# First expert pass without loops, and another order of loads and turns at the start of a two-layer decoder step

**Profile.** The page is one execution under the profiler, slowest core; times in us unless marked ns, Lnnn a source line. Parts: engine busy times, 40 slices in busy tenths (PEclk is TensorE's granted clock), DMA queues, the critical chain, the costliest instruction groups (busy, mean ns, idle before and its releaser), DMA issues.

```text
span 1852.2 us, 25117 instructions
## 1 busy us (share of the span) xinstructions
PE 1746.4 (94%) x9587; PEld 1485.3 (80%) x9587; DVE 1403.6 (76%) x1639; ACT 1077.6 (58%) x1047; POOL 79.3 (4%) x86
## 2 busy tenths in 40 slices
PE   5998989999999989988999999999989999999996
PEld 4997739999999878476888877888878888888875
DVE  5656665665577956646888977988878889888896
ACT  2544444443445445335777766777767777777774
POOL 0000010000000000100000000000000010000000
PEclk8999879999999989688999999999999999999998
DMA  8654654555652345635999998999989999999993
GB/s 255 219 191 160 223 187 161 182 177 168 215 189 92 102 156 186 263 104 207 376 360 380 384 363 319 374 374 382 370 313 374 366 383 374 374 383 370 377 385 113
DMA packets 285928, 506.07 MB, mean 273 GB/s; under 512 B 8144, under 2 KB 100304, under 8 KB 285258
## 3 DMA queue, kind: packets, MB, share of 16 engines
q1 hardware_dynamic: 271946, 449.59, 69.2%
q0 software_dynamic: 13856, 54.75, 7.9%
HBM read 491.93 MB, written 13.33 MB: 273 GB/s over the span
## 4 chain that ended last, share of the span: by engine, by line
PE 87%; DVE 5%; DMA 3%; ACT 2%; issue 2%; SPq 0%; DVEq 0%; ACTq 0%; POOLq 0%
PE bank L1020 16%; PE bank L1022 16%; PE bank L1021 16%; PE bank L662 9%; PE bank L663 8%; PE bank L664 8%; PE bank L686 3%; PE bank L727 2%; PE bank L678 2%; PE bank L805 1%; PE bank L830 1%; DMA raw<-in_w_xk 1%; DVE wlo L1870 1%; PE bank L655 1%; PE bank L657 1%
## 5 line engine op out<-in xcount | busy, mean ns | idle before, releaser
L1870 DVE TENSOR_TENSOR wlo<-raw,whi 128x2048 fp32r<-128x2048 f32 x333 | 761.6, 2288 | 110.6 <-ACT whi L1337 110.4
L1337 ACT ACTIVATE whi<-raw 128x2048 fp32r<-128x2048 f32 x333 | 638.3, 1917 | 225.2 <-PE bank L1022 225.2
L1020 PE MATMUL bank<-whi,xeh 128*128 128x512 f32 x896 | 362.2, 404 | 12.2 <-DVE wlo L1870 11.6
L1022 PE MATMUL bank<-whi,xel 128*128 128x512 f32 x896 | 354.6, 396 | 0.0
L1021 PE MATMUL bank<-wlo,xeh 128*128 128x512 f32 x896 | 352.5, 393 | 0.0
L662 PE MATMUL bank<-xh,whi 128*128 128x264 f32 (+1 forms) x1056 | 308.4, 292 | 19.0 <-DVE xl L1506 8.0
L1435 DVE TENSOR_TENSOR wlo<-raw,whi 128x2048 fp32r<-128x2048 f32 (+1 forms) x93 | 210.9, 2268 | 145.6 <-ACT whi L1084 145.2
L663 PE MATMUL bank<-xl,whi 128*128 128x264 f32 (+1 forms) x1056 | 304.1, 288 | 0.0
L664 PE MATMUL bank<-xh,wlo 128*128 128x264 f32 (+1 forms) x1056 | 303.7, 288 | 0.0
L1084 ACT ACTIVATE whi<-raw 128x2048 fp32r<-128x2048 f32 (+1 forms) x93 | 175.6, 1890 | 178.8 <-PE bank L664 164.9
L662 PEld LDWEIGHTS bank<-xh,whi 128*128 128x128 f32 x1056 | 204.0, 193 | 20.8 <-issue 16.3
(11 more groups left out here) (314 smaller groups left out, 1878.9 us busy)
## 6 DMA issues: line engine op xcount, KB each, us to landing
raw<-in_moe_w_gate SPq DMA_DIRECT2D x112, 1024.0 KB, 6.2
raw<-in_moe_w_up SPq DMA_DIRECT2D x112, 1024.0 KB, 6.5
raw<-in_moe_w_down SPq DMA_DIRECT2D x112, 1024.0 KB, 6.3
kv<-in_cache_mem_k POOLq DMA_DIRECT2D x16, 1024.0 KB, 5.5
raw<-in_b_w_pw SPq DMA_DIRECT2D x12, 1024.0 KB, 5.4
raw<-in_ffn_w_gate SPq DMA_DIRECT2D x11, 1024.0 KB, 5.3
raw<-in_ffn_w_up SPq DMA_DIRECT2D x11, 1024.0 KB, 5.3
raw<-in_w_xk SPq DMA_DIRECT2D x8, 1024.0 KB, 10.9
```

Of the source, the lines that this page charges most:

```text
L1020: pe.matmul(y[:, :], x_hi, w_hi, start=starts, stop=False)
L1022: mm = pe.matmul(y[:, :], x_lo, w_hi, start=False, stop=stops)
L1337: act.activation(whi[:, n % SPLIT, :], raw[:, n % RAW, :], ACT.Copy).then_inc(hi_done, 1)
L1870: dve.tensor_tensor(wlo[:, n % SPLIT, :], raw[:, n % RAW, :], whi[:, n % SPLIT, :].bitcast(F32), ALU.subtract).then_inc(lo_done, 1)
```

**Starting point.**

| | us |
|---|---|
| median of 3 runs | 1848.44 |
| lowest, highest | 1844.55, 1849.54 |
| profiled execution | 1853.98 |
| its span | 1852.2 |

**Computes.**

```python
for i in range(DEPTH):                       # memory keys and values, 256 memory tokens
    mn = rmsnorm(mem_prompt, norm_mem[i])    # x * rsqrt(mean(x*x) + eps) * g
    k, v = mn @ w_xk[i], mn @ w_xv[i]        # both are outputs

def trunk(x, mem_k, mem_v, conv_buf, ...):
    for i in range(2):
        hn = rmsnorm(h, norm_mix[i])
        h = h + (gmlp_mixer if i == 0 else conformer_conv)(hn, ...)
        h = h + cross_attention(rmsnorm(h, norm_xattn[i]), mem_k[i], mem_v[i], w_xq[i], w_xo[i])
        hn = rmsnorm(h, norm_ffn[i])
        h = h + (swiglu if i == 0 else moe_swiglu)(hn, ...)
    return rmsnorm(h, norm_final)

def moe_swiglu(h, ...):                      # 8 experts, the top 2 of each token, inner width 3584
    for e in range(8):
        out = out + gates[..., e:e + 1] * swiglu(h, w_gate[e], w_up[e], w_down[e])
```

**Modification.** PE, ACT, DVE and SP run the experts of pass 0 as straight code. The memory tokens come in two halves with a semaphore each; two weight pieces are issued before x. The rows are loaded by ACT's queue as 352 runs of 512 bytes, (row, block of 128 features), and three transposes turn them; the copy to `vecs` sorts them. The memory tokens are multiplied with `spread`, the unit matrix scaled by the reciprocal roots, which turns and scales them in one product. `mh` and `ml` read the banks; ACT copies `memT`, after split 1. The scaling of `wr` stands behind the values' pieces, its load behind the mask of `wsT`; `bsb` also waits for x.

```diff
-    rows = at("rows", [NV, D], F32, e_off + 37376)
+    rows = at("rows", [P, 3, P], F32, e_off + 37376)
+    spread = at("spread", [P, 2, P], F32, e_off + 45568)
...
     def _(sp):
-        sp.dma_start(mem_in[:, :, :], a["mem_prompt"][0].rearrange("(m p) d -> p m d", p=P)).then_inc(ld_mem, 16)
-        for v0, n, name in ((V_MIX, 2, "norm_mix"), ...
-            sp.dma_start(rows[v0:v0 + n, :], a[name]).then_inc(ld_rows, 16)
-        sp.dma_start(rows[V_DW:NV, :], a["b_w_dw"][0]).then_inc(ld_rows, 16)
-        (x_in, samples, ws_in)
+        for m in range(2):
+            sp.dma_start(mem_in[:, m, :], a["mem_prompt"][0, m * P:(m + 1) * P, :]).then_inc(ld_mem[m], 16)
         for n, (w, k0, nk, c0, _, _) in enumerate(PIECES):
+            if n == 2:
+                (x_in, samples, ws_in)
...
-            with sp.Fori(0, EXPERTS - 1) as e:
-                for i, (de, p) in enumerate(TURN):
-                    load(ps, e, i, de, p)
+            if isinstance(ps, int) and ps == 0:
+                for e in range(EXPERTS - 1):
+                    for i, (de, p) in enumerate(TURN):
+                        load(ps, e, i, de, p)
+            else:
+                (the loop)
...
     def _(pool):
-        pool.dma_start(wr[:, :, :], a["moe_w_router"][0].rearrange("(t p) n -> p t n", p=P)).then_inc(ld_wr, 16)
+        pool.wait_ge(ld_x, 32)
         pool.wait_ge(*job_out("vec"))
         pool.dma_start(bsb[:, :, :], a["a_b_s"].to_broadcast([P, KT, P])).then_inc(ld_misc, 16)
...  (after the mask of wsT)
+        pool.dma_start(wr[:, :, :], a["moe_w_router"][0].rearrange("(t p) n -> p t n", p=P)).then_inc(ld_wr, 16)
...
     def _(pe):
-        pe.wait_ge(ld_rows, 160)
+        pe.wait_ge(ld_rows, 16 * 12)
         y = aux("vec")
-        for k in range(KT):
-            mm = turn(y[:, k * NV:(k + 1) * NV], rows[:, k * P:(k + 1) * P], NV)
+        for t in range(3):
+            n_rows = min(P, NV * KT - t * P)
+            mm = turn(y[:, t * P:t * P + n_rows], rows[0:n_rows, t, :], n_rows)
...  (for each block k of features and half m)
-                    mm = turn(y[:, kk * MEM + m * P:kk * MEM + (m + 1) * P], mem_in[:, m, k * P:(k + 1) * P], P)
+                    mm = pe.matmul(y[:, kk * MEM + m * P:kk * MEM + (m + 1) * P], mem_in[:, m, k * P:(k + 1) * P],
+                                   spread[:, m, :], start=(kk == 0 and m == 0), stop=True, skip_group_check=True)
...  (PE; ACT and DVE likewise)
+            if isinstance(ps, int) and ps == 0:
+                for e in range(EXPERTS - 1):
+                    expert(ps, e, e % 2)
+            else:
+                (the loop over q and expert 6)
...
     def _(act):
+        for v0, n, name in ((V_MEM, 2, "norm_mem"), (V_MIX, 2, "norm_mix"), ... nine names
+            act.dma_start(rows[v0 * KT:(v0 + n) * KT, 0, :], a[name].rearrange("v (k p) -> (v k) p", p=P)).then_inc(ld_rows, 16)
+        for t in range(3):
+            j0, j1 = max(0, 16 * t - V_DW), min(TAPS, 16 * (t + 1) - V_DW)
+            r = (V_DW + j0 - 16 * t) * KT
+            act.dma_start(rows[r:r + (j1 - j0) * KT, t, :], a["b_w_dw"][0, j0:j1, :].rearrange("v (k p) -> (v k) p", p=P)).then_inc(ld_rows, 16)
         (root of the memory tokens)
         split(0)
-        memory_hi(0, mh)
-        for n in range(1, SPLIT):
-            split(n)
+        act.wait_ge(*job_out("vec"))
+        for k in range(KT):
+            act.wait_ge(aux_ready, AUX["mem_t"] + k // 2 + 1)
+            act.activation(mh[:, k, :], job_bank("mem_t", k // 2)[:, (k % 2) * MEM:(k % 2 + 1) * MEM], ACT.Copy,
+                           scale=vecs[:, k, V_MEM:V_MEM + 1]).then_inc(mh_done, 1)
+        split(1)
+        for j in range(4):
+            act.wait_ge(m_done, 2 * j + 2)
+            job_copy("mem_t", j, memT[:, 2 * j:2 * j + 2, :].rearrange("p k m -> p (k m)"))
+        split(2)
...
     def _(dve):
-        dve.wait_ge(ld_mem, 16)
         for m in range(2):
+            dve.wait_ge(ld_mem[m], 16)
             (sum of squares of half m)
...
         for m in range(2):
-            dve.tensor_scalar(mem_in[:, m, :], mem_in[:, m, :], small[:, 6 + m:7 + m], None, ALU.mult).then_inc(mem_n, 1)
-        job_copy("vec", 0, vecs[:, :, :].rearrange("p k v -> p (k v)"), P, KT * NV)
-        for j in range(4):
-            job_copy("mem_t", j, memT[:, 2 * j:2 * j + 2, :].rearrange("p k m -> p (k m)"))
+            dve.tensor_scalar(spread[:, m, :], ident[:, :], small[:, 6 + m:7 + m], None, ALU.mult).then_inc(mem_n, 1)
+        dve.wait_ge(aux_ready, AUX["vec"] + 1)
+        dve.tensor_copy(vecs[:, :, :].rearrange("p k v -> p v k"), job_bank("vec")[:, 0:NV * KT].rearrange("p (v k) -> p v k", k=KT))
         split(0)
-        memory_lo(0, mh, ml, m_done)
+        for k in range(KT):
+            dve.wait_ge(mh_done, 2 * (k // 2) + 2)
+            (ml[:, k, :] = bank * vecs[:, k, V_MEM] - mh[:, k, :], then_inc(m_done, 1))
         split(1)
         (x to hT, its square, ws_0)
-        dve.wait_ge(ld_wr, 16)
-        dve.tensor_tensor(wr[:, :, :], ...)
         split(2)
         pieces("k0", 4, to_sbuf(kT, 0))
         rms_feed("mix0", "rms_mix0", V_MIX)
         pieces("v0", 4)
+        dve.wait_ge(ld_wr, 16)
+        dve.tensor_tensor(wr[:, :, :], ...)
```

More of the change, by code:

```diff
@@ L310, in build_step @@
         sem(n) for n in ("x_done", "xn_done", "xh_done", "xoh_done", "osh_done", "mh_done", "m_done", "sq_done"))
-    consts, ld_mem, ld_x, ld_rows, ld_ws, ld_misc, ld_state, ld_wr, ld_grow = (
-        sem(n) for n in ("consts", "ld_mem", "ld_x", "ld_rows", "ld_ws", "ld_misc", "ld_state", "ld_wr", "ld_grow"))
+    consts, ld_x, ld_rows, ld_ws, ld_misc, ld_state, ld_wr, ld_grow = (
+        sem(n) for n in ("consts", "ld_x", "ld_rows", "ld_ws", "ld_misc", "ld_state", "ld_wr", "ld_grow"))
+    ld_mem = [sem(f"ld_mem{m}") for m in range(2)]
     kv_in = [sem(f"kv{i}_in") for i in range(3)]
@@ L417, in _ @@
     def _(sp):
-        sp.dma_start(mem_in[:, :, :], a["mem_prompt"][0].rearrange("(m p) d -> p m d", p=P)).then_inc(ld_mem, 16)
-        for v0, n, name in ((V_MIX, 2, "norm_mix"), (V_XATT, 2, "norm_xattn"), (V_FFN, 2, "norm_ffn"), (V_MEM, 2, "norm_mem"),
-                            (V_ALNG, 1, "a_ln_g"), (V_ALNB, 1, "a_ln_b"), (V_BDW, 1, "b_b_dw"), (V_BLNG, 1, "b_ln_g"),
-                            (V_BLNB, 1, "b_ln_b")):
-            sp.dma_start(rows[v0:v0 + n, :], a[name]).then_inc(ld_rows, 16)
-        sp.dma_start(rows[V_DW:NV, :], a["b_w_dw"][0]).then_inc(ld_rows, 16)
-        sp.dma_start(x_in[:, 0:2, :], a["x_prompt"][0].rearrange("(m p) d -> p m d", p=P)).then_inc(ld_x, 16)
-        sp.dma_start(x_in[0:TS, 2, :], a["x_sample"].rearrange("b s d -> (b s) d")).then_inc(ld_x, 16)
-        sp.dma_start(ws_in[:, :, :], a["a_w_s"][0].rearrange("g t s -> t g s")).then_inc(ld_ws, 16)
+        for m in range(2):
+            sp.dma_start(mem_in[:, m, :], a["mem_prompt"][0, m * P:(m + 1) * P, :]).then_inc(ld_mem[m], 16)
         for n, (w, k0, nk, c0, _, _) in enumerate(PIECES):
+            if n == 2:
+                sp.dma_start(x_in[:, 0:2, :], a["x_prompt"][0].rearrange("(m p) d -> p m d", p=P)).then_inc(ld_x, 16)
+                sp.dma_start(x_in[0:TS, 2, :], a["x_sample"].rearrange("b s d -> (b s) d")).then_inc(ld_x, 16)
+                sp.dma_start(ws_in[:, :, :], a["a_w_s"][0].rearrange("g t s -> t g s")).then_inc(ld_ws, 16)
             if n >= RAW:
@@ L441, in run_pass @@
                 load(ps, 0, p - OPEN, 0, p)
-            with sp.Fori(0, EXPERTS - 1) as e:
-                for i, (de, p) in enumerate(TURN):
-                    load(ps, e, i, de, p)
+            if isinstance(ps, int) and ps == 0:
[3 more added lines that the diff above has]
+            else:
+                with sp.Fori(0, EXPERTS - 1) as e:
+                    for i, (de, p) in enumerate(TURN):
+                        load(ps, e, i, de, p)
         def end_pass(ps):
@@ L1052, in run_pass @@
                 piece(ps, 0, p - OPEN, 0, p, 0)
[L1053 to L1056, removed]
+            if isinstance(ps, int) and ps == 0:
+                for e in range(EXPERTS - 1):
+                    expert(ps, e, e % 2)
+            else:
+                with pe.Fori(0, EXPERTS // 2 - 1) as q:
+                    expert(ps, 2 * q, 0)
+                    expert(ps, 2 * q + 1, 1)
+                expert(ps, EXPERTS - 2, 0)
         for name, j in (("yb", 1), ("yb", 2), ("pos", 0)):
@@ L1132, in memory_hi @@
                     .then_inc(mh_done, 1)
+        for v0, n, name in ((V_MEM, 2, "norm_mem"), (V_MIX, 2, "norm_mix"), (V_XATT, 2, "norm_xattn"), (V_FFN, 2, "norm_ffn"),
+                            (V_ALNG, 1, "a_ln_g"), (V_ALNB, 1, "a_ln_b"), (V_BDW, 1, "b_b_dw"), (V_BLNG, 1, "b_ln_g"),
+                            (V_BLNB, 1, "b_ln_b")):
+            act.dma_start(rows[v0 * KT:(v0 + n) * KT, 0, :], a[name].rearrange("v (k p) -> (v k) p", p=P)).then_inc(ld_rows, 16)
+        for t in range(3):
```

(41 more changed lines are left out.)

**Predicted.** TensorE, with 87% of the chain, bounds the kernel, so only its waits can be won: 17.9 us of jumps plus 15 of opening make 33, from a median of 1848.4 to 1815.5 us; own range 1811 to 1820.

**Outcome.** New time over old: 0.984, so faster.

The changed kernel takes 1819.3 us (median of 4 runs, 1817.6 to 1822.7) against 1849.0 for the kernel before (4 runs, 1844.6 to 1851.6) on the same chip: a ratio of 0.984 (95% interval 0.982 to 0.987), 29.7 us less. Forecast were 33 us and 1815.5.

The account below looks back on a forecast made before the run.

Parts of the forecast that it names:

- The jumps: Expert stage: writing the experts out removes the loop's two jumps back, 9.0 + 8.9 = 17.9 us.
- rivals 3 and 4: Expert stage: 3, fresh written-out code stalls, 1863, chance 0.05; 4, stalls come at any fetch, opening alone gains, 1833, chance 0.05.
- Piece 0: Opening: the first weight piece, issued right behind the memory tokens, is in at 9.5 us instead of 22.7.
- The rows: Opening: norm rows issued by ScalarE at SP's price from 0.9 to 4.9 us, the last landing near 8.5.
- if `rows` lands after 12: Opening: a sign named beforehand that the forecast is wrong, norm rows landing after 12 us.
- rival 1: Opening: rows or weights land late, or the drained queue comes again; opening gains 5 to 8 us, 1824 in all, chance 0.15.
- 2.5 us of low clock: First dense product: 2.5 us of the opening's 15 us gain comes from TensorE being busy until it starts.
- Rival 2: Opening: shared DMA engines, so only SP's issue time of 3.3 us is saved, or all given back; 1827 to 1830, chance 0.07.
- The router's scaling: Scaling of the router weights moves behind `v0`, where VectorE idles 2.55 us between splits.

Follow-up runs that it names:

- e4: The changed kernel with the loop over expert pairs put back in VectorE's program alone; one run, 1839.5 us.
- e3: The changed kernel with the loop over expert pairs put back in TensorE's program alone; one run, 1835.5 us.
- e2: The changed kernel with the expert loops put back on all four engines, so only the opening differs from the kernel before; 1834.8 us, ratio 0.990.
- e10: The changed kernel with the loop over expert pairs put back in ScalarE's program alone; one run, 1822.6 us.
- e5: The kernel before with its norm rows as 352 runs of 512 bytes, still on SP ahead of the weights; one run, 1848.0 us.
- e6: The changed kernel with the norm rows again as 44 rows of 4 KB, still on ScalarE's queue; one run, 1832.3 us.
- e9: The changed kernel with SP holding back weight piece 1 and everything behind it until the norm rows are in; one run, 1818.0 us.

**Why the prediction was right.**

**The jumps: right in size, half right in cause.** 18.1 us against 17.9. I read VectorE's late `build_sf` as the cause. `e4` shows that it is enough; `e3` shows that TensorE's own jump costs 8 us by itself, and in `e2`, with all engines looping, it is TensorE's own that shows. The trace of the kernel before had a sign of it, ahead of `build_sf`, that the prediction passed over:

```profile
1104.36 0.29 PEld L1020 LDWEIGHTS bank<-whi,xeh 128*128 128x128 f32 x1 [2.80 <-issue]
1104.37 0.79 PE L1020 MATMUL bank<-whi,xeh 128*128 128x512 f32 x1 [2.38 <-DVE wlo L1870]
```

The weight load names "issue", and the `wlo` that was last ready before it (started at 1101.23, 2.29 long) was done at 1103.5. So TensorE stood 2.38 and 2.89 us, 5.3 of the 9.0; the rest is half clock behind each stand. The size was safe since it was taken from the difference of steps, not from the rows in the gap.

**Fresh code doesn't stall** (rivals 3 and 4): experts 1 to 5 written out take 120.2 each. The Trainium skill (Runtime: NRT & Kernel Launch, Instruction fetch mechanics) says that straight-line fetching is mostly hidden and that a taken branch out of the window waits for its page. The traces agree for TensorE and VectorE (120.2 straight, 8.0 to 9.8 more with a jump), and ScalarE's turn (`e10`) shows no wait. Which part of a jump is fetching, no row shows.

**Piece 0: right.** Forecast in at 9.5, split at 9.68. The reason, rows that hold up the queue, is what `e5` and `e6` show. It was not worth all of it: `e5` left piece 0 at 16.5, since rows, x, samples and `ws_in` were still ahead of it. Of the 13.1 us between 22.75 and 9.68, 6.2 are the cut of the rows (6.5 by `e6`) and 6.8 the rest: the place in the order, with the rows on the other queue and the memory tokens in halves.

**The rows: the step that was mis-sized.** "At SP's price they run 0.9 to 4.9 ... The last rows land near 8.5." They ran from 0.82 to 6.53, 0.48 us each instead of 0.33, and landed at 12.4: I had costed 3.6 us from the last issue to landing, as if the rows met no traffic, where 5.8 passed. So TensorE's first work opened at 12.50 instead of 8.5, 4.0 us late: 1.6 by the issues, 2.2 by the landing. `e9` shows that what SP sends beside them is half of the 4.0. The prediction's own sign, "if `rows` lands after 12", came true; rival 1 had this event but priced it at 7 to 10 us of the opening, and it cost 3.2.

**What stood behind it kept its distances.** From 12.50 to x's turn is 11.25 us, forecast were 11.8 (8.5 to 20.3). The memory products took 5.14 us, with the turn of the rows 5.5 (12.50 to 18.00) against 6.2 (8.5 to 14.7). Piece 0's product behind them took 5.75 (18.00 to 23.75) against 5.6 (the forecast's own terms, 14.7 and 5.4, make 20.1 and not 20.3); before it took 8.0, so 2.2 of the 2.5 us of low clock came back. The 5.14 is in part chance: five other traces of this opening took 5.00 to 6.14 us for the same products. The copy of the vectors took 0.79, not 0.52, and VectorE's split behind it began at 13.99 instead of 11.5. The first two slices of `ml` came right behind that split, the other six waited 0.33 us for ScalarE's `mh`; TensorE waited for neither.

**Rival 2, only issue time saved**: wrong. It gave 3.3 us for the opening; 11.8 came. But its reason has a core: a separate queue doesn't shield from long rows (`e6`).

**The router's scaling**, priced at 0 behind `v0`, is 0.22 us there:

```profile
76.46 0.22 DVE L1622 TENSOR_TENSOR wr<-wr,vecs 128x64 f32<-128x64 f32 x1
```

**Sum.** 17.9 + 15 = 33 forecast. By the traces 18.1 + 11.8 = 29.9; the two comparisons of medians gave 29.7 and 32.0. 1819.3 lies 0.7 us inside the forecast's own range of 1811 to 1820. That it does is in part luck, since one program's executions differ by 6 us in the middle stage alone, and by its own sign (rows after 12) the opening's path was wrong.

**What to carry to other kernels.**

Take a loop's cost from the difference between steps with and without the jump; the rows in the gap show only the engine that was last, and another can hide a cost of the same size beside it, so unroll every engine whose jump costs (here TensorE and VectorE together; ScalarE's was free). Where the DMA share is near zero while work is queued, look for a small transfer with few long rows in front of it: cut it into many short runs before reordering anything, and don't count on another engine's queue to get round it. A load on a second queue is not alone: price its landing with the large transfers that the first queue sends at the same time. And before a lead of 1 or 2 us is believed, look how far the same milestone moves between traces of one program (here 1.6 us at x's turn, 6 us at the experts).

**What the runs showed of the hardware.**

- A loop's jump back cost TensorE's program 8.0 to 8.3 us alone and VectorE's 9.2 to 9.8 alone, 8.2 to 9.0 together, ScalarE's nothing measurable. These jumps were taken in a stage in which DMA moved mostly 360 to 385 GB/s.
- 176 KB in 44 rows of 4 KB delayed a 1 MB transfer queued behind them by 6.2 us (`e5`) and one on another engine's queue by 6.5 us (`e6`).
- DMA issues of ScalarE took 0.42 us for the first and 0.41 for each of the last three (1.22 for 3), 0.48 from start to start over twelve; SP's had run at 0.33. The short runs are part of that: SP's took 0.40 with them (`e5`), ScalarE's 0.40 with the long rows (`e6`).
- TensorE's first work after the start ran at some 6 records per us and later at 10, with a granted clock of 1.00 in both; an fp32 product of 128x128 came to 5.14 / 16 = 0.32 us there, 0.24 later. In `e5` the first dense product too began with a record every 0.21 us (21.3 to 25.3), then every 0.12, with a granted clock of 1.00 in both; in the kernel before the pace of 0.21 stood beside 0.50.
- One program's middle stage took 804.4 or 810.4 us, with TensorE busy 749.8 and 755.5 us for the same records at a mean granted clock of 0.94 and 0.93.
